# A decoder layer on eight cores: one sample row's products moved between TensorE and VectorE, with buffers and order of work relabelled

**Profiler page.** The page is one execution under the profiler, slowest core; times in us unless marked ns, Lnnn a source line. Parts: engine busy times, 40 slices in busy tenths (PEclk is TensorE's granted clock), DMA queues, the critical chain, the costliest instruction groups (busy, mean ns, idle before and its releaser), DMA issues.

```text
span 756.1 us, 9904 instructions; the slowest of 8 cores (746.7 to 756.1 us)
## 1 busy us (share of the span) xinstructions
PE 694.5 (92%) x3860; PEld 340.4 (45%) x3860; DVE 447.9 (59%) x721; ACT 187.0 (25%) x534; POOL 30.0 (4%) x44
## 2 busy tenths in 40 slices
PE   4999999999999999899999999988798889987894
PEld 4986878884788972222223222222222222222221
DVE  4898987758796246566666555536622362251545
ACT  4777464311322200322112221111100000002323
POOL 1103111101100000000000000000000000000000
PEclk9999999999999999999999999999999988886886
DMA  8989656869998999999999999999999999999901
GB/s 216 338 299 304 232 171 194 220 214 270 323 317 256 325 341 320 340 338 335 340 331 338 335 330 340 332 337 333 316 342 339 339 339 338 330 337 334 288 29 28
DMA packets 37485, 221.74 MB, mean 293 GB/s; under 512 B 4278, under 2 KB 4564, under 8 KB 13504
## 3 DMA queue, kind: packets, MB, share of 16 engines
q1 hardware_dynamic: 34816, 212.78, 85.6%
q0 software_dynamic: 2624, 8.33, 4.1%
HBM read 219.64 MB, written 1.47 MB: 292 GB/s over the span
## 4 chain that ended last, share of the span: by engine, by line
PE 66%; DMA 24%; DVE 5%; ACT 2%; SPq 2%; issue 1%; DVEq 0%; ACTq 0%
PE banks L759 26%; DMA raw_pairs<-in_weights 9%; PE banks L726 8%; PE banks L768 7%; DMA raw_late<-in_weights 5%; DMA wide<-in_weights 5%; DMA raw_probs<-in_weights 5%; PE banks L788 4%; PE banks L960 3%; PE banks L806 3%; PE banks L710 2%; PE banks L712 2%; PE banks L711 2%; PE banks L935 2%; PE banks L937 2%; PE banks L936 2%
## 5 line engine op out<-in xcount | busy, mean ns | idle before, releaser
L759 PE MATMUL banks<-raw_late,activations 128*64 128x512 f32 x192 | 88.8, 638 | 6.4 <-DMA wide<-in_weights 3.0
L759 PE MATMUL banks<-raw_pairs,activations 128*64 128x512 f32 x208 | 91.0, 645 | 2.0 <-DMA raw_probs<-in_weights 1.3
L1465 ACT ACTIVATE banks<-banks 128x128 f32<-128x128 f32 x148 | 39.1, 265 | 174.2 <-PE banks L788 174.2
L759 PE MATMUL banks<-raw_own,activations 128*64 128x512 f32 x200 | 71.7, 630 | 0.9 <-DMA raw_pairs<-in_weights 0.9
L759 PE MATMUL banks<-activations 128*64 128x512 f32 x112 | 59.5, 666 | 8.1 <-issue 3.1
L759 PE MATMUL banks<-raw,activations 128*64 128x512 f32 x152 | 62.2, 659 | 4.4 <-DMA raw<-in_weights 4.4
L759 PE MATMUL banks<-raw_probs,activations 128*64 128x512 f32 x112 | 41.8, 650 | 3.6 <-DMA raw_probs<-in_weights 3.0
L533 DVE TENSOR_TENSOR w_low<-raw,w_high 128x1024 fp32r<-128x1024 f32 x33 | 39.1, 1219 | 4.4 <-ACT w_high L1201 4.4
L726 PE MATMUL banks<-x_high_own,w_high 128*128 128x258 f32 x192 | 40.0, 290 | 0.0
L759 PEld LDWEIGHTS banks<-raw_late,activations 128*64 128x64 f32 x192 | 23.0, 143 | 37.6 <-issue 37.5
L2058 DVE SCALAR_TENSOR_TENSOR tmp<-banks,vector_sb,band_rope_scores 64x512 f32<-64x512 f32 x11 | 8.3, 757 | 53.2 <-ACT band_rope_scores L1445 53.2
(11 more groups left out here) (352 smaller groups left out, 1448.9 us busy)
## 6 DMA issues: line engine op xcount, KB each, us to landing
raw<-in_weights SPq DMA_DIRECT2D x42, 1024.0 KB, 14.5
raw_pairs<-in_weights SPq DMA_DIRECT2D x32, 1024.0 KB, 32.7
raw_late<-in_weights SPq DMA_DIRECT2D x29, 1024.0 KB, 33.2
raw_own<-in_weights SPq DMA_DIRECT2D x26, 1024.0 KB, 33.9
activations<-in_weights SPq DMA_DIRECT2D x15, 1024.0 KB, 32.5
raw_probs<-in_weights SPq DMA_DIRECT2D x14, 1024.0 KB, 33.9
wide<-in_weights SPq DMA_DIRECT2D x11, 1024.0 KB, 22.6
qu_rows<-in_weights SPq DMA_DIRECT2D x8, 1024.0 KB, 33.4
```

What stands on the lines that cost most here:

```text
L759: ins = nc.tensor.matmul(ps[side * OWN:(side + 1) * OWN, bank, :], x[i][:, 0:OWN], w, start=first and i == 0, stop=last and i == len(x) - 1)
L1465: ins = nc.scalar.activation(block_, block_, ACT.Copy, accum_out=summed(e)[:, 4 * side + n:4 * side + n + 1])
```

**Old kernel.**

| | before |
|---|---|
| time, median of 3 | 762.16 us (760.73 to 762.38) |
| profiled execution, time | 758.15 us |
| profiled execution, span of the slowest core | 756.1 us (cores 746.7 to 756.1) |
| TensorE busy, matmul | 694.5 us (92%) |
| VectorE busy | 447.9 us (59%) |
| ScalarE busy | 187.0 us (25%) |
| DMA | 221.74 MB, mean 293 GB/s |

**Reference program.**

```python
def run_layer(h, p_i, ..., attend, ...):
    xn = rmsnorm(h, g_mix)
    q, k, v, u = jnp.split(xn @ w_in, ...)          # rotary on q and k
    o = attend(q, k, v, lam)                        # differential softmax attention
    o = (rmsnorm(o, g_sub) * (1.0 - lam_init)).reshape(B, S, ATTN_WIDTH)
    pool_out, pool_state = pool_mixer(u, pool_prefix, pos0, w_pool, pool_scale)
    h = h + jnp.concatenate([o, pool_out], axis=-1) @ w_out
    gate, up = jnp.split(rmsnorm(h, g_ffn) @ w_gate_up, 2, axis=-1)
    h = h + (jax.nn.silu(gate) * up) @ w_down
    h = h + jax.nn.sigmoid(rmsnorm(h, g_ple) @ w_ple_gate) * (p_i @ w_ple_proj)
    return h, k, v, pool_state

def reference(...):
    hp = run_layer(x_prompt, ...)    # 512 prompt rows
    hs = run_layer(x_sample, ...)    # 8 sample rows, with paged caches of 512 positions
    return rmsnorm(hp, g_final), rmsnorm(hs, g_final), ...
```

**Modification.**

- In each group of gate and up, the sample's row is on TensorE in one pair of four (the last) and on VectorE in three; before, two and two. In each group of the last product it is on TensorE in one pair (the third) instead of two.
- The buffers of six chunks around 26 to 30, and of their successors, are exchanged (`BY_HAND`): chunk 26 goes to slot 9 and 27 to slot 14 (were 21 and 22), 28 to slot 2, 29 and 30 to 21 and 22. The waits for the pooled output move to chunks 26 and 27 with them.
- The two sides of the last sum of the down product are turned into two banks one behind the other, ahead of the statistics of the rows; the sample's scaled row is awaited one pair later.
- The kept half of each mixed sum is copied by ScalarE instead of VectorE; the splits of chunk 25 are made earlier on ScalarE and VectorE.

```diff
--- before.py
+++ after.py
PE   4999999999999999899999999988798889987894 -149,10 +149,10 PE   4999999999999999899999999988798889987894
     if P_WA <= p < P_GU:
         return p >= P_WA + 2
     if P_GU <= p < P_DN:
-        return (p - P_GU) % 4 >= 2
+        return (p - P_GU) % 4 == 3
     if P_DN <= p < P_PP:
         return (p - P_DN) % DNQ % 3 != 1 and (p - P_DN) % DNQ > 1
-    return p >= P_PG and (p - P_PG) % 4 in (1, 2)
+    return p >= P_PG and (p - P_PG) % 4 == 2
 
 
 def mac_counts():
PE   4999999999999999899999999988798889987894 -219,9 +219,9 PE   4999999999999999899999999988798889987894
 PAIR_SLOTS = {21: AT["key", 6], 22: AT["key", 6], 23: AT["key", 7], 24: AT["key", 7]}
 LOW_SLOTS = (25, 26)
 ROWS_SLOT = 27
-BY_HAND = {26: 21, 27: 22, 28: 9, 29: 14, 30: 2, 31: 3, 32: 0, 33: 1, 34: 23, 35: 24, 36: 10, 37: SCORE_SLOT, 38: 21, 39: 22,
-           40: 4, 41: 16, 42: 9, 43: 14, 44: 17, 45: ROWS_SLOT, 46: 0, 47: 2, 48: 3, 49: 1, 50: 7, 51: 8, 52: 13, 53: 23,
-           54: 5, 55: 6, 56: 24, 57: 10, 58: SCORE_SLOT, 59: 11, 60: 21, 61: 22, 62: 12, 63: 25, 64: 26}
+BY_HAND = {26: 9, 27: 14, 28: 2, 29: 21, 30: 22, 31: 3, 32: 0, 33: 1, 34: 23, 35: 24, 36: 10, 37: SCORE_SLOT, 38: 9, 39: 14,
+           40: 4, 41: 16, 42: 2, 43: 21, 44: 17, 45: ROWS_SLOT, 46: 0, 47: 22, 48: 3, 49: 1, 50: 7, 51: 8, 52: 13, 53: 23,
+           54: 5, 55: 6, 56: 24, 57: 10, 58: SCORE_SLOT, 59: 11, 60: 9, 61: 14, 62: 12, 63: 25, 64: 26}
 SLOT_13_UNTIL = GU0 + 30
 EARLY_LOADS = {15: 12, 9: 13}
 SUMMED_READ = {3: 4, 4: 8, 16: 12, 17: KD}
PE   4999999999999999899999999988798889987894 -586,7 +586,9 PE   4999999999999999899999999988798889987894
 
         def turned_bank(e, side):
 
-            return 3 if side == 0 or 2 <= e <= E_PG else {0: 1, 1: 2}.get(e, 0)
+            if side == 0 or 2 <= e <= E_DN or e == E_PG:
+                return 3
+            return {0: 1, 1: 2, E_PG + 1: 0}.get(e, JUNK_BANK)
 
         def summed(e):
 
PE   4999999999999999899999999988798889987894 -625,9 +627,9 PE   4999999999999999899999999988798889987894
                     held = STREAM[before][1] if before is not None and STREAM[before][0] == "w" else None
                     if kind == "w" and held is None and slot in (7, 8):
                         sync.wait_ge(S["v_weighed"], 7)
-                    elif c == 28:
+                    elif c == 26:
                         sync.wait_ge(S["pout_ready"], 2)
-                    elif c == 29:
+                    elif c == 27:
                         sync.wait_ge(S["pout_ready"], 2)
                         sync.wait_ge(S["u_stored"], 16)
                     elif held is None and slot in PAIR_SLOTS:
PE   4999999999999999899999999988798889987894 -776,10 +778,20 PE   4999999999999999899999999988798889987894
 
                     if side == 0:
                         pe.wait_ge(S["mac"], SUM_MACS[e])
-                    if turned_bank(e, side) == 3 and (e or side):
-                        pe.wait_ge(S["s_reduced"], 2 * e + side if e > 2 or side else 2 * e - 1)
-                    elif e > 2:
+                    if side == 0:
+                        if e in (1, 2, E_PP, E_PP + 1, E_PG):
+                            pe.wait_ge(S["s_reduced"], 2 * e - 1)
+                        elif e:
+                            pe.wait_ge(S["s_reduced"], 2 * e)
+                    elif turned_bank(e, side) == 3:
+                        pe.wait_ge(S["s_reduced"], 2 * e + 1)
+                    elif e == E_DN + 1:
+                        pe.wait_ge(S["h_scaled"], 4)
+                        pe.wait_ge(S["h_squared"], 4)
+                    elif e == E_PG + 1:
                         pe.wait_ge(S["sigmoided"], 1)
+                    elif e > 1:
+                        pe.wait_ge(S["s_reduced"], 2 * e)
                     for n in range(4):
                         ins = turn(ps[:, turned_bank(e, side), n * P:(n + 1) * P], ACCS[e][side][:, n * P:(n + 1) * P], P)
                     ins.then_inc(S["s_turned"], 1)
PE   4999999999999999899999999988798889987894 -1158,16 +1170,15 PE   4999999999999999899999999988798889987894
                     else:
                         pe.wait_ge(S["h_scaled"], 4)
                     for i in range(4):
-                        if j == 0 and i == 1:
+                        if j == 0 and i == 2:
+                            pe.wait_ge(S["h_scaled"], 4)
                             pe.wait_ge(S["hs_scaled"], 2)
-                        elif j == 0 and i == 2:
-                            pe.wait_ge(S["h_scaled"], 4)
                         pair(P_PG + 4 * j + i, PGATE_BANKS[j], i == 0, i == 3)
                         if j == 0:
                             if i == 0:
                                 s_turn(E_DN + 1, 0)
+                                s_turn(E_DN + 1, 1)
                                 own_stats(1)
-                                s_turn(E_DN + 1, 1)
                             elif i == 1:
                                 s_turn(E_PP, 0)
                                 s_turn(E_PP, 1)
PE   4999999999999999899999999988798889987894 -1345,8 +1356,8 PE   4999999999999999899999999988798889987894
                 copy_pooled()
                 exp(4)
                 exp(5)
+                high_to(25)
                 pool_high()
-                high_to(25)
                 prob_high(4)
                 high_to(26)
                 prob_high(5)
PE   4999999999999999899999999988798889987894 -1373,6 +1384,7 PE   4999999999999999899999999988798889987894
                         else:
                             act.wait_ge(S["xw_used"], 3 * i + j + 1)
                     nc.scalar.activation(mixed_part(dt), mixed_sum(dt, 0), ACT.Copy).then_inc(S["mixed_taken"], 1)
+                    nc.scalar.activation(kept_part(dt), mixed_sum(dt, 1), ACT.Copy).then_inc(S["kept_taken"], 1)
 
                 def o_square(s):
                     act.wait_ge(S["o_whole"], 3 * s + 3)
PE   4999999999999999899999999988798889987894 -1494,8 +1506,8 PE   4999999999999999899999999988798889987894
                 s_reduce(E_DN, 1)
                 h_square(3)
                 s_reduce(E_DN + 1, 0)
+                s_reduce(E_DN + 1, 1)
                 own_root(1)
-                s_reduce(E_DN + 1, 1)
                 sample_square(1)
                 s_reduce(E_PP, 0)
                 s_reduce(E_PP, 1)
PE   4999999999999999899999999988798889987894 -1826,6 +1838,7 PE   4999999999999999899999999988798889987894
                 low_to(23)
                 scale_probs(4)
                 scale_probs(5)
+                low_to(25)
                 keep_pooled()
                 rotate(6)
                 chunk_used(dve, AT["u", 7])
PE   4999999999999999899999999988798889987894 -1848,7 +1861,6 PE   4999999999999999899999999988798889987894
                     if g in (0, 8):
                         dve.wait_ge(S["w_used"], 2 * TILE_AT[7] + 1 + g // 8)
                     tt(whole[g], xh3[:, g, 0:SEQ].bitcast(F32), xl3[:, g, 0:SEQ].bitcast(F32), ALU.add).then_inc(S["x_whole"], 1)
-                low_to(25)
                 prob_sums(4)
                 prob_low(4)
                 prob_sums(5)
PE   4999999999999999899999999988798889987894 -1893,11 +1905,6 PE   4999999999999999899999999988798889987894
                     tt(ws, ws, p3[:, :, :, 1], ALU.add).then_inc(S["sample_paired"], 1)
                     tt(ws_new, ws_new, q2_[:, :, 1], ALU.add).then_inc(S["sample_paired"], 1)
 
-                def take_kept(dt):
-
-                    dve.wait_ge(S["mixed_taken"], dt + 1)
-                    nc.vector.tensor_copy(kept_part(dt), mixed_sum(dt, 1)).then_inc(S["kept_taken"], 1)
-
                 def take_sums(s):
 
                     chunk_used(dve, value_chunk(KD * s + KD - 1))
PE   4999999999999999899999999988798889987894 -1944,18 +1951,14 PE   4999999999999999899999999988798889987894
                     W.wait()
                     stt(o_t[:, q], o_t[:, q], g_sub, o_root, ALU.mult, ALU.mult).then_inc(S["o_normed"], 1)
 
-                take_kept(0)
                 nat_low(2)
                 x_whole(EARLY_SUMS)
-                take_kept(1)
                 x_whole(EARLY_SUMS + 1)
                 for g in range(1, KD):
                     if g + 2 < KD:
                         nat_low(g + 2)
                     if g == SAMPLE_MIX:
                         take_pairs()
-                    if g + 1 < KD:
-                        take_kept(g + 1)
                     for n in (EARLY_SUMS + 2 * g, EARLY_SUMS + 2 * g + 1):
                         if n < KD:
                             x_whole(n)
PE   4999999999999999899999999988798889987894 -2098,12 +2101,12 PE   4999999999999999899999999988798889987894
                 dve.wait_ge(S["p_landed"], 16)
                 sample_macs(P_PP, range(2))
                 h_scale(3)
-                sample_macs(P_PP + 1, range(2))
-                own_rstd(1)
                 hs_add(8, E_DN + 1, 8)
```

(4 more changed lines are left out.)

**Predicted.** The prediction took the weight stream as the bound, so only earlier idle DMA and the tail after the last chunk count. Its terms, -3 - 4 - 4.8 + 1.5 = -10.3 us, gave 752 us, between 746 and 759.

**Effect.** The kernel now needs 3.2% less time.

| | before | changed |
|---|---|---|
| time, median of 4 | 761.44 us (760.70 to 762.38) | 749.27 us (737.41 to 751.36) |
| ratio | | 0.9684, 95% interval 0.9655 to 0.9713 |
| profiled execution: time, span | 758.15, 756.1 us | 737.41, 735.3 us |
| TensorE / VectorE busy | 694.5 / 447.9 us | 676.4 / 509.6 us |

In three of the changed kernel's four runs two cores of one die were 11 us or more behind all others; the ratio leaves such runs out, so it says 24 us where the medians say 12. In the diff ahead of the prediction, the "@@" marks that open each hunk were overwritten by the slices' TensorE line; the lines of code are as they should be.

The account below looks back on a forecast made before the run.

Parts of the forecast that it names:

- direct gain none: Gate and up: DMA is already full, so TensorE's savings there only lengthen its wait for weights; gain none.
- 3 us of stream: Before gate and up: kept sums off VectorE save about 0.4 us each, some nine times before the output chunks' release.
- a lead from the first gap: Idle DMA, 151 to 156 us: new buffer order restarts it some 4 us sooner, idled away unless VectorE gets ahead.
- the second gap: DMA share 0.37 from 232 to 238 us, waiting for VectorE's last additions on the output chunks.
- -4 - 4.8 + 1.5: Tail: hole filled, about 4 us; two pairs without sample parts, 4.8 us; VectorE takes about 1.5 us back.
- a hole at the second pair: Tail: TensorE idles from 686.89 to 692.55 us for the sample's scaled row; a pair without sample part saves about 4 us.
- two pairs that lose their sample product: Tail, last product: two pairs lose their sample parts on TensorE, 2 x 1.19 us each, saving 4.8 us.
- VectorE takes about 1.5 us back: End of tail: VectorE gains 11 us of work, mostly in idle time, but writes the last link, costing about 1.5 us.

**Why the prediction was wrong: the tail was priced too low, and the first comparison held more than the change.**

The main cause of the gain is the tail, the embedding's products after the down product. Two edits are made there: the two sides of a sum are turned into two banks one behind the other, with the sample's scaled row earlier on VectorE; and the last product has its sample row on VectorE in three pairs of four instead of two. With both undone and all else changed, the kernel measured 0.9975 of the kernel before (0.9943 to 1.0007), the same as the kernel before against itself; with them it measured 0.9831 (0.9784 to 0.9878). That is 1.44% or 10.8 us. The forecast said -10.3 us in sum and 752 us; side by side the change measured -12.7 us (0.9831) and -9.1 us (0.9879). In the first comparison it measured -24 us (0.9684), more than double the forecast. That the sum comes near the side-by-side values is in part luck: the tail was priced 3.5 us too low, and 3 us were booked for a part whose gain the time does not show.

- **Gate and up, "direct gain none": right.** That part alone on the kernel before measured 1.0007 (0.9972 to 1.0041). VectorE's work in the stage rises from 98.02 to 130.39 us of 152 in the profiles before and changed. TensorE's clock fell to about 0.81 there on six of eight cores, which cost nothing, since the DMA ran at a share of 1.00 on all. The idea tested afterwards, that this fall leaves a better clock to the tail, did not hold: with gate and up back at two of four the tail's clock was 0.89, with the change 0.88.
- **The middle (buffers exchanged, kept sums on ScalarE, chunk 25 split earlier), "3 us of stream": a little high for the stream, and not seen in the time.** Side by side the mean core had 0.8 MB more by 309 us, 2.4 us of stream, and ended its stream 1.9 us earlier. With the middle alone put back the kernel measured 0.9896 of the kernel before, against 0.988 for one on the same chip that kept it and had gate and up put back instead: 1.2 us, inside the intervals. That a lead from the first gap is idled away was seen rightly, but it happened earlier than forecast: the mean lead was 0.7 MB at 156 us and 1.2 MB at 170 us, and nothing was left of it at 189 us, ahead of the second gap. What arrived came from the second gap (0.1 MB at 227 us, 0.9 MB at 250 us).
- **The tail, "-4 - 4.8 + 1.5": the step that failed.** The prediction took 4 us for a hole at the second pair, 4.8 us for two pairs that lose their sample product, and gave 1.5 us back to VectorE: 7.3 us were forecast, 10.8 measured. Two things were left out. First, the second bank for the turned sums removes ScalarE's 1.22 us between two turns, at three places, and the scaled row no longer waits for 2.2 us of other additions on VectorE. With the order of the turns put back alone, the kernel took 745.0 us instead of 741.7: 3 us (its profiled tail ran at a lower clock, so part of that may be the clock's). Second, the old tail is a chain of TensorE work, so each core pays for its clock: in the profile before, 33.3 us followed the last weight on a core at 0.75 and 24.2 us on one at 0.89. The new tail is carried by VectorE and by the arrival of the weights and depends less on the clock, 15.9 to 21.7 us at clocks of 0.82 to 0.93. Going from the old sharing to the new, with the old order of the turns in both, was worth 1.04% or 7.8 us. The split between the two edits is rough: in the profiled executions the mean core's span fell by 2.7 us with the sharing and by 4.5 us with the order. The forecast took two products of 1.19 us a pair and one hole as the whole price, and did not see that the slowest core is the one with the slow tail.
- **"VectorE takes about 1.5 us back": not how the new tail ends.** VectorE has 11 us more to do in the tail and is nearly without gaps from 687 to 716 us. Yet on six of eight cores the end is set by the weights of a late pair: TensorE waited for those of the seventh until 710.95 us on core 4, which is the slowest core with and without the change, while before no wait for weights was left after 679.67. The old tail had been so slow that it never met the stream. On the other two cores the chain waits for no weights after 677 us; on one of them it is VectorE's additions, nearly without a break from 687 to 726.3 us. They end at 737.5 us, within 0.1 us of the slowest, so VectorE's work and the stream are level now. No run isolates the 1.5 us.
- **The comparison.** One kernel, the one before, took 761.4, 745.7, 753.5 and 748.4 us on four occasions. Its stream ran at 334.5 GB/s from 309 to 480 us in the first and 336.6 GB/s in a later profile; kernels with and without each part of the change ran at 337.7 to 339.3 GB/s beside each other. Over the 400 us in which the stream sets the pace, 334.5 against 338.7 GB/s is 5 us; the kernel before also had a tail of 29.5 us at a mean clock of 0.81 in the first profile, and 25.3 us at 0.88 in the later one. Together with the 9 to 13 us of the change this comes near the 20.8 us between the two first profiles. That sum is argued, not shown: what lowered rate and clock in the first runs of the kernel before stays open.

The Trainium skill, "Perfetto Trace Analysis", section "Optimization Strategies", advises to optimize those engines on the critical path that TensorE waits for. The traces agree for the turns (1.22 us of ScalarE between two turns, removed for 3 us); for the sharing the reverse applied: TensorE's own work was the chain (34.5 us busy of the 40 from 690 to 730 us on the slowest core of a later profile of the kernel before), and VectorE, busy for 21.4 us of them, was given more.

The Trainium skill, "HBM Reference", section "Specifications (TRN2)", states that two cores share the bandwidth of a domain. No run here isolates that. Where cores fell behind early, they did so in twos: with the old sharing of the last product put back, cores 4 and 5 took 745.9 and 749.1 us and the other six 737.6 us or less, and up to 147 us core 4 moved 234 GB/s and core 6, which kept up, 253 GB/s. But these rows point away from the bandwidth: the DMA share of core 4 was 0.74, below the 0.80 of core 6, and its TensorE ran at a clock of 0.84 instead of 1.00. That the clock held the loads back is read from these rows and was not tested.

**What to carry to other kernels.**

When a streamed kernel ends in a tail of compute, look at whether its chain still waits for weights: where it does not (here after 679.67 us, 70 us before the end), every microsecond taken from that chain counts in full until the chain meets the stream, while the same kind of edit in the streamed stage (here gate and up, ratio 1.0007) gives nothing. Price such a chain on the slowest core at its own clock, and count every place where a shared bank makes two steps take turns. And measure both kernels side by side before explaining a large number: here the kernel before alone moved by 16 us between occasions, more than the change is worth.

**What the runs showed of the hardware.**

- TensorE's clock from 309 to 480 us depended on the mix of work, but not on it alone. With the sample's row in two pairs of four it was 0.98 to 1.00 on every core in three profiles. With it in one pair of four, none to six of the eight cores ran at 0.81 to 0.83, by the profile, and the others at 0.94 to 0.99 (eight profiles). Where it was low the engine was busy for 167 to 171 of 171 us.
- A lower clock of TensorE did not slow the weights in gate and up, where the DMA share was 1.00: 340 GB/s at 0.99 and at 0.82 side by side.
- In two profiles the clock was lowered on two neighbouring cores from the start (0.84 up to 147 us, 1.00 on the others). These two had 2.0 to 2.4 MB of weights less by 147 us, and the later of them ended 11.5 and 11.8 us behind the other six.
- The rate of the stream was nearly the same for all kernels run together after the first comparison (336.6 to 337.1 GB/s, 337.7 to 339.3 GB/s) and differed more from one occasion to the next (334.5 to 339.3 GB/s).
